# The transposes of the gathered expert rows: written as ordinary matmuls with a tile position

## The chip, the cores and the metric

The kernel runs on one core of one Trainium2 chip. The metric is the device time in microseconds (us), taken on that core; the smaller, the better. Five engines work side by side and meet at semaphores: TensorE (PE in the profile, its weight loads are shown apart as PEld), VectorE (DVE), ScalarE (ACT), GpSimd (POOL) and SyncE (SP), which here does nothing but issue transfers. "Name q" (SPq, DVEq) is the sequencer of an engine.

## The reference, cut to what matters

One layer of a decoder is computed for 256 prompt tokens and 8 sample tokens, 264 rows in all, in float32: a norm, one input projection, retention and block-sparse attention, an output projection, and then a mixture of 32 experts, of which each token uses two. The change lies in that last part:

```
def hier_moe(h, w_rg, b_rg, w_re, b_re, w_gate, w_up, w_down):
    ...
    a = jnp.einsum('bld,edf->blef', h, w_gate)
    u = jnp.einsum('bld,edf->blef', h, w_up)
    act = jax.nn.silu(a) * u * combine.astype(h.dtype)[..., None]
    return jnp.einsum('blef,efd->bld', act, w_down)
```

The model width is 1024, an expert's width is 256, so each expert has three matrices of 1 MB.

## The kernel before, in words

The kernel is written engine by engine, each with its own program in a fixed order. From 0 to about 485 us of the profiled execution it does the mixers and the projections. Then the router follows: a long row of small VectorE operations that finds two experts per token and writes a table of row numbers for each expert (32 rows, `CAP`, for each). From about 506 us the experts run in the order of their numbers, e = 0 to 31.

What TensorE does for the experts:

- `pair_x(p)` calls `x_tr` (line 1166) for a pair of experts, 2p and 2p + 1. GpSimd has gathered 64 rows of 1024 numbers from memory into one half of `rows_b` (`xg[0]` on partitions 0 to 63, `xg[1]` on 64 to 127; line 605). `x_tr` turns them: for each of 8 values of k, it takes 64 rows by 128 columns with a stride of 8 numbers (`k:DM:KT`) and writes 128 by 64 into `zps[0]` (line 1176). VectorE then copies and scales all 512 columns into `xgT` (`x_copy`, line 1713, tile `gain`).
- `gate_up(e)` (line 1187): 32 matmuls, in four column tiles of the array that work side by side, into `nps`.
- ScalarE and VectorE make the hidden row (lines 815 and 1720, tile `qdT`), `h_tr(e)` (line 1198) turns it with two ordinary matmuls against the identity.
- `quad_down(q, half)` (line 1210): the down projection of four experts at once, and then the rows are added back (lines 1225 and 1229).

In the loop over e, TensorE's order is: `gate_up(e)`; for even e the next pair's `x_tr`, of pair e/2 + 1; for e from 5 with e % 4 in (1, 2) a `quad_down`; `h_tr(e)`; for e % 4 = 2 the turn of the selection matrix (line 874); then what is due of the additions. So `x_tr` of pair 0 stands ahead of everything, that of pair 1 between `gate_up(0)` and `h_tr(0)`, that of pair 4 between `gate_up(6)` and the second `quad_down` of the first four experts. There are 16 calls of `x_tr`. A loop for experts with more than 32 rows follows the main one.

Weights: SyncE issues them in program order. There are 7 sets of buffers (`SETS`), filled ahead. `gate_up_in(e)` for e = 7 and up waits for `gate_up(e - 7)` (`e_GU`), and `down_in(e)` waits for the `quad_down` that read the buffer (`e_D`); the queue is in order, so a wait for `e_D` also holds what stands behind it. The downs of the last four experts are issued last.

Of the kernel before, what the change touches and what calls it, by code (L numbers as in the profile page):

```python
# [23 lines left out]
DM = 1024  # L24
KT = DM // P
# [12 lines left out]
CAP = 32  # L38
# [136 lines left out]
def build(nc, x_prompt, x_sample, cache_k, cache_v, state_ret, page_table, norm_mix, w_in, w_ret_o, w_att_o,  # L175
# [3 lines left out]
    with ctx:  # L179
# [3 lines left out]
        def pb(name, shape):  # L183
            return ctx.enter_context(nc.psum_tensor(name, shape, F32))
# [79 lines left out]
        xg = [rows_b[2 * CAP * i:2 * CAP * (i + 1), :] for i in range(2)]  # L264
# [53 lines left out]
        zps = [pb(f"zps{i}", [P, 512]) for i in range(2)]  # L318
# [5 lines left out]
        def cc(name, rows=P):  # L324
            a, b = COL[name]
            return cst[0:rows, a:b]

        ident, ones, upper = cc("ident"), cc("ones"), cc("upper")
# [541 lines left out]
        def _(pe):  # L870
            pe.wait_ge(s_ident, 16)

            def tr(out, in_, rows):
                return pe.transpose(out, in_, ident[0:rows, 0:rows])  # L874
# [13 lines left out]
            for t, r in enumerate(ROWS):  # L888
                mm = pe.matmul(bps[:, P * t:P * t + r], st[0:r, 9 + t:10 + t].to_broadcast([r, P]), ident[0:r, 0:r],
                               start=True, stop=True)  # L890
# [122 lines left out]
            for m in range(2 * N_IN):  # L1013
# [20 lines left out]
                if m == 63:  # L1034
                    pe.wait_ge(d_N, 1)
                    pe.wait_ge(r_N, 2 * RH)
                    for j in range(2):
                        mm = tr(nps[0][:, P * j:P * (j + 1)], ydec[:, P * j:P * (j + 1)], P)
# [55 lines left out]
            for h in range(AH):  # L1094
                c, hc = h // 4, h % 4
                mm = pe.matmul(mps[:, NB * h:NB * (h + 1)], vo[:, P * hc:P * (hc + 1)], ident[:, 64 * c + h:64 * (c + 1):AH],
                               start=True, stop=True)
# [18 lines left out]
            for n in range(N_O):  # L1116
                for fb in range(2):
                    m = 80 + 2 * n + fb
                    k = 2 * n + fb
# [12 lines left out]
            for t, r in enumerate(ROWS):  # L1132
                mm = tr(bps[0:r, 512 + 64 * t:512 + 64 * t + G + NE], lgs[:, P * t:P * t + r], G + NE)
            mm.then_inc(t_log, 1)
            pe.wait_ge(t_oh, 1)
            for t in range(3):
                for u in range(t + 1):
                    lhs = ones[0:ROWS[u], :] if u < t else upper[0:ROWS[u], :]
                    mm = pe.matmul(mps[:, NE * t:NE * (t + 1)], lhs, oh[0:ROWS[u], u, :], start=(u == 0), stop=(u == t))
# [12 lines left out]
            for t, r in enumerate(ROWS):  # L1152
                mm = pe.matmul(mps[0:NE, 512:513], oh[0:r, t, :], ones[0:r, 0:1], start=(t == 0), stop=(t == 2))
# [12 lines left out]
            def x_tr(par, x_value, copied, picked, rows):  # L1166

                if copied is not None:
                    pe.wait_ge(e_Tc, copied)
                if picked is not None:  # L1170
                    pe.wait_ge(e_pickTc, picked)
                pe.wait_ge(x_in2[par], x_value)
                pe.sem_inc(past_wait, 1)
                for k in range(KT):
                    at = slice(2 * CAP * par, 2 * CAP * par + rows)
                    mm = pe.transpose(zps[0][:, 2 * CAP * k:2 * CAP * k + rows], xg[par][0:rows, k:DM:KT], ident[at, at])  # L1176
                mm.then_inc(e_T, 1)

            def gate_up(par, x, b, x_copied, landed):
# [43 lines left out]
            def add_rows(t, q, half, rows):  # L1223

                return pe.matmul(accs[t][:, 512 * half:512 * (half + 1)], pickT[q % 2][0:rows, P * t:P * (t + 1)],
                                 ysb[0:rows, 512 * half:512 * (half + 1)], start=False, stop=True, skip_group_check=True)
# [26 lines left out]
            def pair_x(p):  # L1253
                x_tr(p % 2, 16 * (p // 2 + 1), p if p >= 1 else None, (p - 1) // 2 if p >= 3 else None, 2 * CAP)
# [50 lines left out]
            with pe.If(extra > 0):  # L1305
                with pe.Fori(0, XT // 2) as j:
                    for a in range(2):
                        x_tr(0, j * 32 + 16 * (a + NPAIR // 2 + 1), j * 2 + (a + NPAIR), j * 2 + (a + NQUAD), CAP)
                        gate_up(0, xgT[0], a, j * 2 + (a + NPAIR + 1), j * 32 + 32 * (-(-NE // SETS) + 1))
                        h_tr(0, j * 2 + (a + NE + 1))  # L1310
                        pick_turn(0, CAP, j * 2 + (a + NQUAD + 1), j * 2 + (a + NPAIR + 1))
                        pe.wait_ge(e_Sc, j * 4 + (2 * a + 2 * NQUAD))
                        for half in range(2):
                            if half:
                                pe.wait_ge(e_Dc, j * 4 + (2 * a + 2 * NQUAD + 1))
                            down(zps[1], 0, [(a, j * 16 + 16 * (-(-NE // SETS) + 1))], half, j * 2 + (a + NE + 1))
                        pe.wait_ge(e_pickTc, j * 2 + (a + NQUAD + 1))
                        pe.wait_ge(e_Dc, j * 4 + (2 * a + 2 * NQUAD + 2))
                        pe.sem_inc(past_wait, 1)
                        for half in range(2):  # L1320
                            for t in range(2):
                                mm = add_rows(t, 0, half, CAP)
                            if half:
                                mm.then_inc(e_C, 1)
                            sample_rows((zps, nps)[half][1], 0, half, CAP)
# [491 lines left out]
```

## Time and profile before

| | us |
|---|---|
| median of 3 runs | 747.92 (746.74 to 750.33) |
| the profiled execution, its own time | 747.92 |
| its span, first to last instruction | 746.0 |
| TensorE busy in the span | 642.1 (86%) |
| VectorE busy | 282.6 (38%) |
| ScalarE busy | 149.0 (20%) |
| data moved by the transfers | 242.86 MB, mean 326 GB/s |

The profiled execution is the median one, and its time is 1.9 us more than its span; both are used as they are. A row of instructions gives a line, an engine, an operation, out<-in by the program's names, shapes, and a count; a bracket gives the idle time of the engine before it and whose end ended it. In the profile a matmul has one record or two; how many is read from the counts.

### The profile page before, as it was taken

The page shows a single profiled execution, that of the slowest core. Times are in us where ns is not written, and L with a number is a line of the kernel's source. Part 1 is how long each engine was busy: PE and PEld are TensorE (multiplying, and loading weights), DVE is VectorE, ACT ScalarE, POOL GpSimd, SP SyncE. Part 2 cuts the span into 40 slices and gives each one's busy share as a digit, 9 for nine tenths or more (in the row PEclk, how much of TensorE's full clock was granted, in tenths as well). Part 3 has the DMA queues.
Part 4 walks back from the last instruction along what each step waited for, and adds up shares of the span by engine and source line. Part 5 has one row for each costly group of instructions (what it writes and reads, how often), then busy time and mean ns, then how long its engine had stood idle before and what let it go on. Part 6 is the DMA issues. An engine that isn't in the chain of part 4 may idle for free.

```text
span 746.0 us, 13519 instructions
## 1 busy us (share of the span) xinstructions
PE 642.1 (86%) x4941; PEld 453.5 (61%) x4941; DVE 282.6 (38%) x1552; ACT 149.0 (20%) x425; POOL 100.9 (14%) x136
## 2 busy tenths in 40 slices
PE   5999999799999688899898999936998996669674
PEld 3888888687888466655432887725754563445431
DVE  3003856978888377610000122264314221111103
ACT  3334324323235112110010000120111111101013
POOL 1455207320000123200000000002010100000000
PEclk9999999899999979999999999957799999897998
DMA  9938998999999888958999889685999999999971
GB/s 307 282 115 309 344 360 277 311 342 382 339 311 338 318 269 279 385 211 305 388 408 386 286 314 418 256 337 198 378 358 384 392 375 401 394 391 403 414 281 74
DMA packets 94901, 242.86 MB, mean 326 GB/s; under 512 B 8834, under 2 KB 54530, under 8 KB 86514
## 3 DMA queue, kind: packets, MB, share of 16 engines
q1 hardware_dynamic: 58050, 193.51, 68.9%
q10 hardware_dynamic: 31200, 31.39, 12.8%
q0 software_dynamic: 5584, 17.08, 7.1%
q8 instruction: 41, 0.67, 0.4%
q14 instruction: 26, 0.21, 0.1%
HBM read 234.88 MB, written 9.11 MB: 327 GB/s over the span
## 4 chain that ended last, share of the span: by engine, by line
PE 61%; DMA 22%; DVE 11%; SPq 2%; issue 2%; ACT 1%; DVEq 0%; ACTq 0%; POOLq 0%
PE zps L903 33%; PE nps L1187 6%; PE nps L1061 5%; DVE kall L1377 4%; DMA ring_all<-in_w_up 3%; DMA headT<-in_w_up 3%; DMA kall<-in_w_up 3%; DMA out<-rows_a 3%; DMA ring_all<-in_w_ret_o 3%; PE zps L1210 2%; DMA kall<-in_cache_k 2%; DMA gain<-v_rows 2%; PE nps L874 2%; PE zps L1176 2%; DMA hT<-in_w_down 1%
## 5 line engine op out<-in xcount | busy, mean ns | idle before, releaser
L903 PE MATMUL zps<-hT,ring_all 128*128 128x264 f32 x1152 | 273.5, 393 | 1.6 <-DVE hT L1558 1.0
L903 PEld LDWEIGHTS zps<-hT,ring_all 128*128 128x128 f32 x1152 | 217.8, 193 | 45.3 <-issue 4.8
L1377 DVE CUSTOM_DVE_ANT_0 kall<-kall,qb 128x128 f32<-128x128 f32 x512 | 128.9, 319 | 67.1 <-DMA kall<-in_cache_k 64.3
L903 PE MATMUL zps<-headT,ring_all 128*128 128x264 f32 x256 | 58.5, 388 | 3.7 <-DMA ring_all<-in_w_ret_o 2.3
L605 POOL DMA_INDIRECT rows_b<-h_rows,tidx_i x16 | 15.1, 941 | 343.4 <-DVEq L1646 195.0
L903 PEld LDWEIGHTS zps<-headT,ring_all 128*128 128x128 f32 x256 | 48.1, 190 | 14.8 <-issue 4.8
L1061 PE MATMUL nps<-ring_all,zret 128*64 128x512 f32 x224 | 51.8, 599 | 3.2 <-DMA ring_all<-in_cache_v 3.2
L1720 DVE TENSOR_TENSOR qdT<-qdT,nps 128x64 f32<-128x64 f32 x32 | 7.1, 221 | 102.0 <-ACT qdT L815 101.7
L1377 DVE DVE_READ_ACCUMULATOR2_ANT scores<- 128x1 f32 x512 | 41.6, 81 | 0.0
L1545 DVE TENSOR_TENSOR hT<-zps,zatt 128x264 f32<-128x264 f32 x8 | 3.5, 433 | 93.7 <-PE zps L903 93.5
L1187 PE MATMUL nps<-ring_all,gain 128*32 128x128 f32 x640 | 24.8, 313 | 13.2 <-DMA ring_all<-in_w_up 12.2
L815 ACT ACTIVATE qdT<-nps 128x64 f32<-128x64 f32 x32 | 7.1, 223 | 144.8 <-PE nps L1187 144.8
L1061 PEld LDWEIGHTS nps<-ring_all,zret 128*64 128x64 f32 x224 | 14.7, 136 | 32.2 <-issue 23.1
L1736 DVE TENSOR_TENSOR xs<-xs,zps 8x512 f32<-8x512 f32 x15 | 10.1, 675 | 62.5 <-PE zps L1229 62.5
L1187 PEld LDWEIGHTS nps<-ring_all,gain 128*32 128x32 f32 x640 | 21.4, 127 | 16.6 <-issue 15.2
L542 POOL TENSOR_TENSOR zt<-zt,cst 128x264 f32<-128x264 f32 x24 | 18.2, 757 | 88.6 <-ACT zret L696 88.6
L649 ACT ACTIVATE zt<-zps 128x264 f32<-128x264 f32 x32 | 12.4, 388 | 79.8 <-PE zps L903 78.0
L1210 PE MATMUL zps<-ring_all,scores 128*32 128x512 f32 x72 | 22.8, 648 | 0.8 <-DVE xs L1736 0.8
L1198 PEld LDWEIGHTS nps<-cst,qdT 64*64 64x64 f32 x128 | 6.7, 135 | 26.7 <-issue 26.1
L1176 PE MATMUL zps<-cst,rows_b 64*128 64x64 f32 x128 | 17.5, 280 | 4.9 <-DMA rows_b<-h_rows,tidx_i 4.9
L694 ACT ACTIVATE zt<-zps 128x264 f32<-128x264 f32 x24 | 9.3, 389 | 55.9 <-PE zps L903 55.9
L1198 PE MATMUL nps<-cst,qdT 64*64 64x64 f32 x128 | 10.9, 246 | 11.1 <-DVE qdT L1720 11.1
(365 smaller groups left out, 814.3 us busy)
## 6 DMA issues: line engine op xcount, KB each, us to landing
kall<-in_cache_k SPq DMA_DIRECT2D x64, 512.0 KB, 6.9
ring_all<-in_cache_v SPq DMA_DIRECT2D x56, 512.0 KB, 7.8
ring_all<-in_w_in ACTq DMA_DIRECT2D x26, 1024.0 KB, 11.4
ring_all<-in_w_gate SPq DMA_DIRECT2D x10, 1024.0 KB, 21.3
ring_all<-in_w_up SPq DMA_DIRECT2D x10, 1024.0 KB, 24.1
ring_all<-in_w_down SPq DMA_DIRECT2D x8, 1024.0 KB, 11.9
ring_all<-in_w_in SPq DMA_DIRECT2D x6, 1024.0 KB, 13.4
kall<-in_w_gate SPq DMA_DIRECT2D x5, 1024.0 KB
```

Of the source, the lines that this page charges most:

```text
L542: pool.tensor_tensor(zt[m % 2][:, :], zt[m % 2][:, :], cst[:, a:a + T], ALU.mult)
L605: pool.indirect_dma_start(out=rows, out_offset=None, in_=h2_rows, in_offset=bass.IndirectOffsetOnAxis(ap=col, axis=0), bounds_check=T - 1, ...
L649: return act.activation(out, in_, ACT.Copy)
L874: return pe.transpose(out, in_, ident[0:rows, 0:rows])
L903: mm = pe.matmul(zps[m % 2][:, 0:T], w[:, k, P * fb:P * (fb + 1)], rhs[:, k, :], start=(k == 0), stop=(k == KT - 1))
L1061: mm = pe.matmul(nps[0][64 * c:64 * (c + 1), :], pw[:, 512 * p + 64 * b:512 * p + 64 * (b + 1)], pages[:, DM * k + 512 * c:DM * k + 512 * ...
L1176: mm = pe.transpose(zps[0][:, 2 * CAP * k:2 * CAP * k + rows], xg[par][0:rows, k:DM:KT], ident[at, at])
L1187: mm = pe.matmul(nps[par][CAP * q:CAP * (q + 1), 0:P].rearrange("p (a f) -> p a f", a=2), x[:, 2 * CAP * k:2 * CAP * k + CAP], w[:, :, k, ...
L1198: mm = pe.matmul(nps[par][at, 256:256 + 64], hid[par][at, :], ident[at, at], start=True, stop=True, tile_position=(64 * h, 64 * h))
L1210: mm = pe.matmul(bank[CAP * i:CAP * (i + 1), 0:512], acT[q % 2][:, 64 * i + CAP * f:64 * i + CAP * (f + 1)], down_w[b].rearrange("p (f n) ...
L1377: ins = v.tensor_tensor_reduce(kh, kh, qb[b % 2][:, P * h:P * (h + 1)], 1.0, 0.0, ALU.mult, ALU.add, scores[:, pg, AH * b + h:AH * b + h + 1])
L1736: v.tensor_tensor(at, at, bank[0:NB, :], ALU.add).then_inc(e_Sc, 1)
```

## The change

`pe.transpose` in `x_tr` becomes `pe.matmul` with the same output, the same stationary operand (the gathered rows), the same moving operand (a 64 by 64 identity), `start` and `stop` set, and the tile position written out: row 0 for even pairs, row 64 for odd ones, column 0. In the built program the two instructions have the same shapes, the same tile size of 64 rows by 128 columns and the same tile position; the mark for the transpose mode is gone. No instruction is added, removed or moved on any engine, and the semaphores stay as they are. The identity times the rows gives the rows turned, by arithmetic in place of a move.

```diff
@@ -1173,7 +1173,8 @@
                 pe.sem_inc(past_wait, 1)
                 for k in range(KT):
                     at = slice(2 * CAP * par, 2 * CAP * par + rows)
-                    mm = pe.transpose(zps[0][:, 2 * CAP * k:2 * CAP * k + rows], xg[par][0:rows, k:DM:KT], ident[at, at])
+                    mm = pe.matmul(zps[0][:, 2 * CAP * k:2 * CAP * k + rows], xg[par][0:rows, k:DM:KT], ident[at, at],
+                                   start=True, stop=True, tile_position=(2 * CAP * par, 0))
                 mm.then_inc(e_T, 1)
```

## Rows read from the trace of the kernel before

**Rows 1.** Chain of waits that ended last, by engine, share of the span.
```profile
PE 61%; DMA 22%; DVE 11%; SPq 2%; issue 2%; ACT 1%; DVEq 0%; ACTq 0%; POOLq 0%
```

**Rows 2.** Stretches: length, busy PE, PEld, DVE, ACT, POOL; granted clock, DMA share, GB/s.
```profile
546.00:616.00 70.00, 64.10 (x942) 37.63 (x942) 19.48 (x64) 8.34 (x30) 5.37 (x6) 0.98 1.02 389
616.00:706.00 90.00, 64.10 (x901) 39.93 (x901) 11.78 (x25) 8.30 (x29) 3.04 (x4) 0.87 1.02 401
706.00:730.00 24.00, 18.11 (x228) 8.08 (x221) 3.04 (x7) 3.30 (x10) 0.00 (x0) 1.00 0.73 273
```

**Rows 3.** SyncE's issues of expert weights: start, us, line, tile.
```profile
511.88 0.34 SPq L452 DMA_DIRECT2D ring_all<-in_w_gate  x1
...
531.90 0.43 SPq L452 DMA_DIRECT2D zret<-in_w_up  x1
543.20 0.38 SPq L456 DMA_DIRECT2D ring_all<-in_w_down  x1
...
553.95 2.49 SPq L452 DMA_DIRECT2D ring_all<-in_w_up  x1
567.78 0.38 SPq L456 DMA_DIRECT2D scr<-in_w_down  x1
```

**Rows 4.** The page's DMA issues: KB each, median us from issue to landing.
```profile
ring_all<-in_w_up SPq DMA_DIRECT2D x10, 1024.0 KB, 24.1
```

**Rows 5.** The same view as rows 2, in stretches of 2 us.
```profile
484.00:486.00 2.00, 1.65 (x8) 0.52 (x7) 1.79 (x6) 0.45 (x2) 0.00 (x0) 1.00 0.56 111
486.00:488.00 2.00, 0.34 (x3) 0.20 (x3) 1.79 (x12) 0.07 (x1) 0.00 (x0) 0.85 1.03 420
...
508.00:510.00 2.00, 1.45 (x28) 1.35 (x32) 0.49 (x1) 0.00 (x0) 0.93 (x1) 0.50 0.01 4
...
518.00:520.00 2.00, 1.56 (x28) 1.22 (x20) 1.62 (x11) 0.22 (x1) 0.00 (x0) 1.00 1.09 266
...
522.00:524.00 2.00, 2.00 (x26) 1.88 (x29) 0.00 (x0) 0.39 (x1) 0.00 (x0) 0.50 1.02 422
...
542.00:544.00 2.00, 2.00 (x25) 0.81 (x21) 0.01 (x1) 0.75 (x3) 0.94 (x1) 1.00 0.42 150
```

**Rows 6.** TensorE in order of time, 506 to 532 us: start, us, instruction, idle before.
```profile
506.58 1.11 PE L1176 MATMUL zps<-cst,rows_b 64*128 64x64 f32 x8 [4.91 <-DMA rows_b<-h_rows,tidx_i]
508.55 3.26 PE L1187 MATMUL nps<-ring_all,gain 128*32 128x128 f32 x64 [0.86 <-DVE gain L1713]
511.74 1.10 PE L1176 MATMUL zps<-cst,rows_b 64*128 64x64 f32 x8
...
516.58 1.96 PE L1187 MATMUL nps<-kall,gain 128*32 128x128 f32 x64
518.46 1.09 PE L1176 MATMUL zps<-cst,rows_b 64*128 64x64 f32 x8
520.92 0.33 PE L1198 MATMUL nps<-cst,qdT 64*64 64x64 f32 x4 [1.36 <-DVE qdT L1720]
...
523.09 3.64 PE L1187 MATMUL nps<-zdec,gain 128*32 128x128 f32 x64
...
531.40 1.09 PE L1176 MATMUL zps<-cst,rows_b 64*128 64x64 f32 x8
```

**Rows 7.** VectorE in order of time, 530 to 532 us.
```profile
530.62 0.36 DVE L1692 TENSOR_TENSOR zret<-cst,zret 128x192 f32<-128x192 f32 x1
531.80 0.22 DVE L1720 TENSOR_TENSOR qdT<-qdT,nps 128x64 f32<-128x64 f32 x1 [0.82 <-ACT qdT L815]
```

**Rows 8.** TensorE, other small matmuls, in order of time.
```profile
324.12 0.71 PE L874 MATMUL bps<-cst,zret 64*128 64x64 f32 x8
```

**Rows 9.** The same view: ordinary matmuls with 128 stationary columns.
```profile
412.15 1.85 PE L1096 MATMUL mps<-cst,zret 128*128 128x8 f32 x16
...
495.50 2.90 PE L1139 MATMUL mps<-zret,cst 128*128 128x32 f32 x12 [9.04 <-DVEq L1619]
```

**Rows 10.** The page's groups: busy us, mean ns of one, idle before.
```profile
L1176 PE MATMUL zps<-cst,rows_b 64*128 64x64 f32 x128 | 17.5, 280 | 4.9 <-DMA rows_b<-h_rows,tidx_i 4.9
L1198 PE MATMUL nps<-cst,qdT 64*64 64x64 f32 x128 | 10.9, 246 | 11.1 <-DVE qdT L1720 11.1
```

## The prediction, as put on record

> **What bounds the kernel now.** I read the chain of waits first. TensorE holds 61% of it and the transfers 22% [rows 1], but these are shares over stages, so the stages come next. The change acts only from 506 us on, in the experts. The stretches [rows 2] show there: from 546 to 616 us the transfer engines are at a share of 1.02 with 389 GB/s, from 616 to 706 us at 1.02 with 401 GB/s. In the second stretch TensorE is busy only 64.1 of 90 us. So from 546 to 706 us the weights' arrival sets the pace, and a slower TensorE costs nothing there as long as SyncE still issues in time. From 706 us the end is a fixed row of steps (the last weights land, `gate_up(30)`, a `quad_down`, the last downs), and the last `x_tr` lies ahead of it.
>
> What decides is therefore when the transfers have nothing to do between 501 and 546 us. The issues [rows 3] tell it: the weights of e = 7 go out at 511.88 us, when `gate_up(0)` ends; the queue then issues until 531.90 us and stands until 543.20 us, where it waits for the second `quad_down`. At 508 to 510 us the transfer share is 0.01, at 542 to 544 us it is 0.42 [rows 5]. The transfers run dry twice, both times because TensorE has not freed buffers. After 543.20 us all the rest of the weights flows at a fixed rate. So the end moves by as much as the `quad_down` before 543.20 us moves, and by nothing else.
>
> That also needs SyncE's later waits for TensorE to have cover. The issue at 567.78 us follows one at 553.95 us [rows 3], and a transfer of this kind lands 24.1 us after its issue [rows 4], so about 578 us: 10 us of cover. Up to there two more `x_tr` calls lie, at most some 2 us.
>
> **The cost of one `x_tr`.** The counts come first [rows 10]. L1198 is an ordinary float32 matmul, two per expert for 32 experts, 64 in all, and the profile has 128 records: two for each matmul. L1176 has 16 x 8 = 128 transposes and 128 records: one each. After the change I expect 256 records, each with a weight load of 128 columns.
>
> The price of such a record: L1096 is an ordinary matmul with 128 stationary columns and only 8 moving ones; 16 records take 1.85 us at full clock, 0.116 us each [rows 9]. L1139 has the same load and 32 moving columns at the half clock: 12 records in 2.90 us, 0.242 us each [rows 9]. So one changed `x_tr` is 16 x 0.116 = 1.86 us at full clock against 1.09 us now, **0.8 us more**. At half clock it is 16 x 0.242 = 3.87 us against 1.11 us [rows 6], **2.8 us more**. That the transposes took 1.11 and 1.09 us at either clock says they are not bound by TensorE's clock; the ordinary ones are.
>
> Bounds for the strided read, which no ordinary matmul of the trace has: eight contiguous transposes of the same shape take 0.71 us [rows 8], the eight strided ones 1.09 us. If the stride costs nothing beside the slower ordinary load, 0.116 us per record stands (a block cannot be under 1.86 us by these rows; the low end would be no gain at all over the present 1.09 us). If the stride multiplies it, it is 0.116 x 1.09/0.71 = 0.18 us, 2.8 us per block, 1.8 us more than now. I take the low price: the strided transposes come to 0.136 us per record, close to 0.116, as if both took a column at about the same pace.
>
> **The calls before 543.20 us, one by one** [rows 6].
> - Pair 0, at 506.58 us, clock at half: +2.8 us. Nothing covers it; VectorE's copy and `gate_up(0)` wait for it, and SyncE's issue at 511.88 us with them. Behind it the gate-up is as cold as before (3.26 us).
> - Pair 1, 511.74 us, full clock: `h_tr(0)` stands right behind it, +0.8 us.
> - Pair 2, 518.46 us: `h_tr(2)` behind it waits 1.36 us for VectorE, which is in its small operations on tile counts. +0.8 us fits in: 0.
> - Pair 3, 531.40 us: +0.8 us, `h_tr(4)` follows at once.
> - Pair 4, before the `quad_down`, full clock: +0.8 us.
>
> Sum without any change of clock: 2.8 + 0.8 + 0 + 0.8 + 0.8 = **+5.2 us**.
>
> **The clock.** It is at 1.00 (2.4 GHz) at 518 us and at 0.50 (1.2 GHz) from 522 us [rows 5]. What TensorE did before: the transposes of pair 2, 1.36 us of waiting, one `h_tr`. The price stands behind it: `gate_up(3)` takes 3.64 us, `gate_up(2)` with the same 64 records took 1.96 us [rows 6]. It also fell after 484 to 486 us, where TensorE was busy 1.65 of 2 us but mostly with transposes [rows 5]. So transposes seem not to keep the clock up, and the changed pair 2 puts 1.9 us of ordinary matmuls in just that place. If the clock stays, `gate_up(3)` saves 1.7 us, the four small tile-base records behind it (4 x 0.126) 0.5 us. `gate_up(4)` would also save 1.7 us, but VectorE's table chain ends at 530.98 us and the hidden row came at 531.80 us [rows 7]: only 0.8 us can be taken, and the remaining 0.9 us of cover swallows pair 3's 0.8 us. Sum: 2.8 + 0.8 + 0 + 0 + 0.8 - 1.7 - 0.5 - 0.8 = **+1.4 us**.
>
> The Trainium skill, "TensorE: Matmul & The Clock Gate", section "Part 4: PE-mode transpose", says that the full clock does not engage for transpose mode since it does not count as activity in the same way. By that rule the clock stays up and the sum is the +1.4 us one; the rows at 484 us and 518 us agree. Another page speaks against the change: "Perfetto Trace Analysis", section "Transposes", wants logical transposes done as transposes and not as standard matmuls. By it each block is dearer, which the count of records in this trace bears out; it is the direction of every block's price above.
>
> **Rivals.**
> - A, my forecast: blocks dearer by 0.8 us, clock held at 521 us: 747.9 + 1.4 = 749.3 us. Chance 0.50.
> - B, slower: the clock falls anyway. The place is 520 to 532 us; before it TensorE still waits for VectorE and then does the three turns of line 874, which stay transposes, and everything has moved by 3.6 us. Then +5.2 us, 753.1 us. A and B lie 3.8 us apart (3.0 us of clock gain and pair 3's 0.8 us); once 2.3 us of that is lost, the sum is over 3.7 us, 0.5% of the time. For it: the clock fell at other waits. Against: 0.8 us of waiting is left, not 1.36. Chance 0.22.
> - C, slower: the strided ordinary load is multiplied, 1.8 us per block. Pair 0 +2.8, pair 1 +1.8, pair 2 +0.4 beyond its cover, pair 3 +0.9 beyond its cover, pair 4 +1.8, less 3.0 of clock: +4.7 us, 752.6 us; with the clock lost too, over 755 us. Chance 0.08.
> - D, faster: pair 0's ordinary matmuls bring the clock up ahead of `gate_up(0)`, which then takes 1.96 in place of 3.26 us, and the block itself runs partly at full clock (+1.8 in place of +2.8). Sum 1.4 - 1.3 - 1.0 = -0.9 us, 747.0 us. Against: at 508 to 510 us, with the gate-up running, the clock was still 0.50 [rows 5]. Chance 0.10; of these 0.03 for a gain over 3.7 us, if later cold stretches went too.
> - E, nothing: the instruction is executed as before, with one record each and 1.09 us a block, or the transfers did not stand at 543 us for TensorE's sake. 747.9 us. Chance 0.10.
>
> **How the numbers follow.** A measurement of this kernel tells about 0.5% (3.7 us) from no change. Predicted is A's 749.3 us. Within 0.5% are A nearly whole (0.48), D (0.07) and E (0.10), together 0.65. Slower are B, C and A's upper tail, 0.32. Faster 0.03. The range reaches down over D's 747.0 to 746.6 us and up over B's 753.1 to 754.0 us; left out are C's upper part and D's luck.
>
> **What would show it.** L1176 with 256 records; a block of about 1.9 us, the first near 3.9 us. The issue that was at 511.88 us at about 514.7 us. The clock at 1.00 from 522 to 530 us and `gate_up(3)` at 1.96 us (A), or 0.50 and 3.64 us (B). The issue that was at 543.20 us at +1.4 us (A) or +5.2 us (B), and the end of the span moved by the same amount; the transfer share from 546 to 706 us still 1.0. I am wrong if the end moves by something else than that issue: then the late stretch isn't bound by the weights' arrival. I am wrong on the price if blocks in the late stretch are far from 1.9 us.

## The result, and the profile after

The changed kernel takes 773.48 us (median of 4 runs, 769.08 to 775.98) against 749.12 us before (746.74 to 752.0): a ratio of 1.0317, 95% interval 1.0255 to 1.0379. That is 19 to 28 us slower; 1.4 us were forecast and the range ended at 754.0 us. The profiled execution took 770.15 us, with a span of 768.3 us against 746.0. Here and below medians are of all runs, while ratios and intervals are of fast-state runs alone, against the kernel before run beside the one in question (its median was 746.96 to 748.06 us in the experiments).

The page after, chain of waits by engine, then the costliest of its groups that answer to [rows 10]:

```profile
PE 73%; DMA 15%; DVE 7%; ACT 2%; issue 2%; SPq 1%; ACTq 0%; DVEq 0%; POOLq 0%
L1176 PE MATMUL zps<-cst,rows_b 64*128 64x64 f32 x256 | 64.6, 407 | 5.1 <-DMA rows_b<-h_rows,tidx_i 5.1
L1176 PEld LDWEIGHTS zps<-cst,rows_b 64*128 64x128 f32 x256 | 62.1, 331 | 8.5 <-issue 8.5
```

There are 256 records as expected, but they keep TensorE busy for 64.6 us where the 128 of before took 17.5: 47.1 us more, for 22.3 us more of span. TensorE's part of the chain went from 61% [rows 1] to 73%.

TensorE after, in order of time, as [rows 6]:

```profile
505.77 4.04 PE L1176 MATMUL zps<-cst,rows_b 64*128 64x64 f32 x16 [5.11 <-DMA rows_b<-h_rows,tidx_i]
510.67 3.64 PE L1188 MATMUL nps<-ring_all,gain 128*32 128x128 f32 x64 [0.86 <-DVE gain L1714]
514.24 4.02 PE L1176 MATMUL zps<-cst,rows_b 64*128 64x64 f32 x16
...
518.60 3.38 PE L1188 MATMUL nps<-ring_all,gain 128*32 128x128 f32 x64
...
523.01 1.95 PE L1188 MATMUL nps<-kall,gain 128*32 128x128 f32 x64
524.89 4.07 PE L1176 MATMUL zps<-cst,rows_b 64*128 64x64 f32 x16
...
531.43 3.64 PE L1188 MATMUL nps<-zdec,gain 128*32 128x128 f32 x64
```

Each block is 4.0 us, not 1.9, at half clock (the first) and at full clock alike. The other 13 blocks all lie between 3.99 and 4.07 us. The lines are one higher from 1187 on, since the change is a line longer.

The issues of SyncE after, as [rows 3]:

```profile
514.37 0.34 SPq L452 DMA_DIRECT2D ring_all<-in_w_gate  x1
...
538.41 0.43 SPq L452 DMA_DIRECT2D zret<-in_w_up  x1
556.14 0.38 SPq L456 DMA_DIRECT2D ring_all<-in_w_down  x1
...
566.74 2.77 SPq L452 DMA_DIRECT2D ring_all<-in_w_up  x1
589.78 0.38 SPq L456 DMA_DIRECT2D scr<-in_w_down  x1
...
593.66 0.84 SPq L452 DMA_DIRECT2D zdec<-in_w_up  x1
620.95 0.38 SPq L456 DMA_DIRECT2D ring_all<-in_w_down  x1
```

And the stretches after (columns as in [rows 2]: length, busy PE, PEld, DVE, ACT, POOL, granted clock, DMA share, GB/s):

```profile
516.00:518.00 2.00, 2.00 (x10) 2.00 (x9) 0.00 (x0) 0.00 (x0) 0.00 (x0) 1.00 0.88 356
518.00:520.00 2.00, 2.00 (x34) 1.72 (x37) 1.53 (x7) 0.22 (x1) 0.93 (x1) 0.54 1.01 426
...
552.00:554.00 2.00, 2.00 (x10) 2.00 (x9) 0.00 (x0) 0.00 (x0) 0.00 (x0) 1.00 0.03 8
...
618.00:620.00 2.00, 2.00 (x14) 0.39 (x8) 0.23 (x1) 0.00 (x0) 0.93 (x1) 0.50 0.09 16
...
546.00:616.00 70.00, 68.60 (x819) 46.00 (x810) 16.74 (x61) 7.46 (x26) 3.74 (x4) 0.90 0.83 315
...
640.00:706.00 66.00, 64.29 (x814) 43.70 (x810) 11.44 (x25) 7.44 (x26) 3.74 (x4) 0.97 1.02 388
```

The issue that ended the first dry spell went from 543.20 to 556.14 us, 12.9 us later. Then the transfers run dry a second time: the issue that was at 594.79 us stands at 620.95 us, and the transfer share is 0.09 just before it. From 640 us on the transfers are full again (1.02). So there are two losses, 12.9 us and the rest of the 22.3 us. Before, the issue of the same place and the last one ahead of it stood here:

```profile
578.77 2.19 SPq L452 DMA_DIRECT2D zdec<-in_w_up  x1
594.79 0.38 SPq L456 DMA_DIRECT2D ring_all<-in_w_down  x1
```

The executions begin the experts at slightly different times (501.7 to 508.4 us in the profiles here), so below the moves are counted from the start of the first `x_tr` block. Before, the issues of e = 7, of e = 10, the restart (543.20), the one at 594.79 and the end lie 5.3, 20.2, 36.6, 88.2 and 239.4 us behind it; after, 8.6, 29.4, 50.4, 115.2 and 262.5 us.

How much transfer time is lost can be read in three stretches that begin 0, 40 and 75 us behind the first block and end at 120 us; first before, then after (columns as above):

```profile
506.58:546.58 40.00, 34.85 (x673) 27.43 (x674) 15.22 (x63) 5.10 (x19) 4.67 (x5) 0.81 0.83 298
546.58:581.58 35.00, 30.68 (x364) 16.34 (x365) 10.86 (x45) 3.48 (x12) 1.87 (x2) 0.95 1.02 398
581.58:626.58 45.00, 42.01 (x672) 25.19 (x664) 9.29 (x20) 6.30 (x22) 3.74 (x4) 1.00 1.02 382
```
```profile
505.77:545.77 40.00, 37.25 (x509) 33.59 (x513) 12.48 (x54) 2.62 (x11) 3.74 (x4) 0.72 0.68 265
545.77:580.77 35.00, 34.31 (x419) 22.15 (x415) 5.78 (x16) 4.09 (x14) 1.87 (x2) 0.95 0.74 279
580.77:625.77 45.00, 44.29 (x508) 28.86 (x507) 12.32 (x48) 4.48 (x15) 2.80 (x3) 0.85 0.82 308
```

The share is lower by 0.15, 0.28 and 0.20, over 40, 35 and 45 us: 6.0 + 9.8 + 9.0 = 24.8 us of transfers, against an end that is 23.1 us later, counted from the first block. The time in which the transfer engines had too little to do accounts for the loss.

### The profile page after: what moved, and what is told of

The parts are those of the page before. It is cut to its first block, busy times and chain, and to the rows that moved or that the text cites. A ratio compares the mean times of both kernels' runs of the same rounds, so it can differ in the third digit from the quotient of the medians.

```text
span 768.3 us, 13775 instructions
## 1 busy us (share of the span) xinstructions
PE 694.2 (90%) x5069; PEld 501.4 (65%) x5069; DVE 282.8 (37%) x1552; ACT 149.0 (19%) x425; POOL 100.9 (13%) x136
## 4 chain that ended last, share of the span: by engine, by line
PE 73%; DMA 15%; DVE 7%; ACT 2%; issue 2%; SPq 1%; ACTq 0%; DVEq 0%; POOLq 0%
PE zps L903 34%; PE nps L1188 8%; PE zps L1176 8%; PE nps L1061 5%; PE zps L1211 4%; DVE kall L1378 3%; DMA kall<-in_w_up 3%; DMA out<-rows_a 3%; DMA ring_all<-in_w_ret_o 3%; DMA gain<-v_rows 2%; PE nps L874 2%; PE bps L1226 2%; DMA hT<-in_w_down 1%; PE zps L874 1%; PE zps L1230 1%
## 5 line engine op out<-in xcount | busy, mean ns | idle before, releaser
L1176 PE MATMUL zps<-cst,rows_b 64*128 64x64 f32 x256 | 64.6, 407 | 5.1 <-DMA rows_b<-h_rows,tidx_i 5.1
L1176 PEld LDWEIGHTS zps<-cst,rows_b 64*128 64x128 f32 x256 | 62.1, 331 | 8.5 <-issue 8.5
L1714 DVE TENSOR_TENSOR gain<-zps,fT 128x512 f32<-128x512 f32 x16 | 11.1, 691 | 54.2 <-PE zps L1176 54.2
L1211 PE MATMUL zps<-ring_all,scores 128*32 128x512 f32 x72 | 27.7, 741 | 0.8 <-DVE xs L1737 0.8
L649 ACT ACTIVATE zt<-zps 128x264 f32<-128x264 f32 x32 | 12.4, 388 | 80.7 <-PE zps L903 78.8
```

Of the source, the lines that this page charges most:

```text
L649: return act.activation(out, in_, ACT.Copy)
L1176: mm = pe.matmul(zps[0][:, 2 * CAP * k:2 * CAP * k + rows], xg[par][0:rows, k:DM:KT], ident[at, at], start=True, stop=True, tile_position= ...
L1211: mm = pe.matmul(bank[CAP * i:CAP * (i + 1), 0:512], acT[q % 2][:, 64 * i + CAP * f:64 * i + CAP * (f + 1)], down_w[b].rearrange("p (f n) ...
L1714: v.tensor_tensor(xgT[par].rearrange("p (k s) -> p k s", k=KT)[:, :, 0:rows], zps[0][:, :].rearrange("p (k s) -> p k s", k=KT)[:, :, 0:row ...
```

## The experiments

Theory M after this reading: the load of strided columns is what an ordinary float32 matmul pays for, and the loss reaches the end only through SyncE's waits for TensorE in the early and middle experts. Rival S: the ordinary mode in a 64-row tile is slow as such. Rival on the second half: every block counts alike.

**Contiguous columns, ordinary matmuls.** ScalarE writes the normed rows with their columns already in `x_tr`'s order, for which it reads with the stride; the reads of `x_tr` become contiguous and the result stays the same.

```diff
-                link(act.activation(h2n[t][0:r, :], xs[0:r, t, :], ACT.Copy, scale=st[0:r, 9 + t:10 + t]))
+                link(act.activation(h2n[t][0:r, :].rearrange("p (k c) -> p k c", k=KT),
+                                    xs[0:r, t, :].rearrange("p (c k) -> p k c", k=KT), ACT.Copy, scale=st[0:r, 9 + t:10 + t]))
...
-                    mm = pe.matmul(..., xg[par][0:rows, k:DM:KT], ident[at, at],
+                    mm = pe.matmul(..., xg[par][0:rows, P * k:P * (k + 1)], ident[at, at],
```

> Changed kernel, but ScalarE writes the rows to memory with their columns already in the order in which x_tr takes them, so that each of the 8 ordinary matmuls reads 128 contiguous columns. Theory M (the ordinary float32 load pays for the stride: 0.238 us per record strided, and two records per matmul): records of about 0.112 to 0.116 us apart, a block of 1.8 to 2.0 us in place of 4.0, no stretch of dry transfers at 616 to 626 us, and a time 1.4 to 5.2 us above before, so 750 to 754 us. Rival S (the ordinary mode in a tile of 64 rows is slow by itself, whatever the stride): records still 0.238 us apart, a block of 4.0 us, 770 to 776 us.

Measured: 754.74 us (10 runs), ratio 1.0092, interval 1.006 to 1.0123. TensorE of this kernel, in order of time:

```profile
507.03 3.64 PE L1177 MATMUL zps<-cst,rows_b 64*128 64x64 f32 x16 [5.35 <-DMA rows_b<-h_rows,tidx_i]
...
515.02 2.00 PE L1177 MATMUL zps<-cst,rows_b 64*128 64x64 f32 x16
...
526.58 1.95 PE L1189 MATMUL nps<-zdec,gain 128*32 128x128 f32 x64
...
535.61 3.32 PE L1189 MATMUL nps<-headT,gain 128*32 128x128 f32 x54
```

Its stretches (columns as above):

```profile
522.00:524.00 2.00, 2.00 (x40) 1.80 (x31) 1.61 (x11) 0.22 (x1) 0.00 (x0) 1.00 0.95 252
...
536.00:538.00 2.00, 2.00 (x46) 1.94 (x42) 0.00 (x0) 0.00 (x0) 0.21 (x1) 0.50 1.04 422
```

A block is 2.00 us at full clock and 3.64 us at half. S falls: same mode, same tile, half the time. This kernel is close to the one that the prediction described, with nearly the price that it used, and it follows the steps for a while: the issue of e = 10 lies 21.6 us behind the first block, 1.4 us later than before, where the forecast's terms up to there give 2.8 + 0.8 - 1.7 = 1.9 us; the clock is at 1.00 over `gate_up(3)`, now 1.95 us. Then a new cold spell comes at 535 us, `gate_up(5)` takes over 3.3 us, and the restart is at 41.5 us, 4.9 us late. That this is near case B's 5.2 us is chance: B has its fall at 520 to 532 us. So also at the right price the forecast of 1.4 us does not hold; this kernel loses 6.9 us (4.5 to 9.2). The reordering itself is not the reason: ScalarE's three copies take 2.13 to 2.17 us each in place of 1.15, but the first block comes only 0.4 us later behind the norm (line 800), and the next kernel has the same reordering.

**Contiguous columns, transposes.** The same two edits on the kernel before.

> The kernel before, with the same re-ordered rows: transposes that read 128 contiguous columns. Theory M: the stride also costs the transposes, a block of 0.71 us (as the eight contiguous ones of line 874) in place of 1.09; the end moves by at most the four uncovered blocks ahead of the issue at 543.2 us, 4 x 0.4 = 1.6 us earlier, so 747.5 to 749.1 us, same within the measurement. Rival S: a block of 1.09 us as before, no change at all. If ScalarE's strided read is slow, the router's stage gets longer and it is slower by that.

Measured: 748.99 us (12 runs), ratio 1.0016, interval 0.9986 to 1.0046: no difference that can be told. TensorE of this kernel:

```profile
507.27 1.11 PE L1177 MATMUL zps<-cst,rows_b 64*128 64x64 f32 x8
514.05 0.71 PE L1177 MATMUL zps<-cst,rows_b 64*128 64x64 f32 x8
```

At full clock the block is 0.71 us in place of 1.09: the stride costs the transposes too. At half clock it is 1.11 us and nothing is gained. Two more rows of this kernel matter for the clock, `gate_up(3)` and `gate_up(4)`:

```profile
517.98 1.96 PE L1188 MATMUL nps<-zdec,gain 128*32 128x128 f32 x64
520.88 1.95 PE L1188 MATMUL nps<-zret,gain 128*32 128x128 f32 x64
```

Both run at full clock (1.00 from 510 to 526 us), though the block ahead of `gate_up(3)` is made of transposes. So the held clock of the kernel with ordinary contiguous matmuls can't be put down to their mode: with the same reordering the transposes have it too, and the next cold spell falls on `gate_up(5)` in both. The restart is 34.1 us behind the first block, 2.5 us earlier than before, but from there to the last downs' issue it takes 173.6 us against 170.8, so in this execution the gain is used up in the stretch at full transfer share. Why is not settled; the medians show no gain either.

**Other strides.** The changed kernel with a column stride of 2, 4 and 3 numbers. The columns are then others than the expert weights expect, so the experts' part of the result is another, with the same work.

```diff
-xg[par][0:rows, k:DM:KT]
+xg[par][0:rows, 256 * (k // 2) + k % 2:256 * (k // 2) + 256:2]
```
```diff
-xg[par][0:rows, k:DM:KT]
+xg[par][0:rows, 512 * (k // 4) + k % 4:512 * (k // 4) + 512:4]
```
```diff
-xg[par][0:rows, k:DM:KT]
+xg[par][0:rows, min(384 * (k // 3), 640) + k % 3:min(384 * (k // 3), 640) + k % 3 + 382:3]
```

> Changed kernel with a column stride of 2 numbers in place of 8 (the columns then meet the wrong rows of the expert weights, so the experts' part of the result is another; the work is the same). Theory M in the form 'any stride halves the rate': records 0.238 us apart, block 4.0 us, about 770 us. Form 'graded by stride': records between 0.112 and 0.238 us apart, near 0.14, block 2.3 us, about 755 us. Rival S: 0.238 us whatever the stride.

> The same with a column stride of 4 numbers (again other columns, the same work). 'Any stride': records 0.238 us apart, block 4.0 us, about 770 us. 'Graded': about 0.18 us apart, block 3.0 us, about 762 us. Rival S: 0.238 us.

> Changed kernel with a column stride of 3 numbers, 12 bytes (other columns, the last blocks overlap, the same work; the experts' part of the result is another). With stride 2 the records stood 0.118 us apart, with stride 4 0.233 us. If the price steps at 16 bytes: 0.118 to 0.125 us, about 750 us. If it is graded between 8 and 16 bytes: 0.17 to 0.18 us, about 757 us. If all over 8 bytes pays in full: 0.233 us, about 768 us.

A full-clock block of each, TensorE in order of time; first stride 2, then 3, then 4:

```profile
517.91 2.09 PE L1176 MATMUL zps<-cst,rows_b 64*128 64x64 f32 x16
```
```profile
521.16 3.00 PE L1176 MATMUL zps<-cst,rows_b 64*128 64x64 f32 x16
```
```profile
522.38 3.99 PE L1176 MATMUL zps<-cst,rows_b 64*128 64x64 f32 x16
```

| stride, numbers (bytes) | block, us | middle distance of two records' starts, us | time, us (one run unless a median) |
|---|---|---|---|
| 1 (4) | 2.00 | 0.112 | 754.74 (median) |
| 2 (8) | 2.09 | 0.118 | 751.89 |
| 3 (12) | 3.00 | 0.174 | 758.03 |
| 4 (16) | 3.99 | 0.233 | 768.35 |
| 8 (32) | 4.02 | 0.238 | 773.48 (median) |

From 2 to 4 the distance is 0.058 to 0.059 us times the stride; from 4 to 8 it hardly grows. Of the forms that were on record, "any stride pays in full" and "a step at 16 bytes" fall; it is graded up to 16 bytes, and 32 bytes cost hardly more than 16. The first, half-clock block is 3.64 us for strides 1 and 2, 3.65 us for 3 and 3.97 us for 4: the short strides depend on the granted clock, at 16 and 32 bytes the block is the same at either level. What holds it there is not shown. It is not the reading of such columns as such, since the transposes read the same columns at 32 bytes with 0.111 us from record to record (0.063 us contiguous, at full clock); the ordinary matmuls go from 0.112 to 0.238 us. Both modes pay for the stride, the ordinary one by a larger factor.

**Which blocks count.** The block is ordinary for some pairs only:

```diff
+                    if ordinary:
+                        mm = pe.matmul(...)
+                    else:
+                        mm = pe.transpose(...)
...
-                x_tr(p % 2, ..., 2 * CAP)
+                x_tr(p % 2, ..., 2 * CAP, p < 5)
```

and `p >= 5`, `p >= 9` and `5 <= p < 9` for the others.

> Only the x_tr blocks of pairs 0 to 4 are ordinary matmuls, the other 11 are transposes as before. Theory M (two spells of dry transfers, the first set by the blocks ahead of the issue that was at 543.2 us and is now at 556.1): that issue moves by about 12 us and the rest follows as before, so +10 to +13 us, 757 to 761 us. Rival C (the clock or the sheer sum of busy time, all blocks alike): 5/16 of the loss of the changed kernel, +7 to +8 us, 754 to 755 us.

> Only pairs 5 to 15 are ordinary, pairs 0 to 4 are transposes. My prediction's claim (from 546 us on all is hidden behind the weights' arrival): no change, 747 to 749 us. Theory M (each block 2.9 us dearer eats the 10 us of cover that the transfers have in front of SyncE's waits, and a second dry spell appears at 600 to 625 us): +6 to +12 us, 754 to 760 us. Rival 'all blocks alike': 11/16 of the loss, +16 us, 764 us.

> Only pairs 9 to 15 are ordinary matmuls, 9 transposes as before. Theory M (the loss comes where SyncE's waits for TensorE outlast the transfers already queued: the issues that were at 543, 568 and 595 us; behind them the queue holds some 24 us of transfers): all 7 dearer blocks are hidden behind the weights' arrival, 747 to 750 us, same. Rival 'all blocks alike': 7/16 of the loss, +10 us, 757 us.

> Only pairs 5 to 8 are ordinary. Theory M: these four blocks lie ahead of the waits for TensorE that were at 568 and 595 us, with about 10 us of transfers queued as cover; they carry all of the loss that pairs 5 to 15 had together (+9 us), less what the blocks of pairs 9 to 11 add: +4 to +9 us, 752 to 757 us. Rival 'all blocks alike': 4/16, +6 us. Together with e7 it decides: by M nearly all of the loss of pairs 5 to 15 is here and none in the last seven, by the rival 4 parts here and 7 parts there.

| ordinary blocks | median, us | ratio to before, interval | restart, later by | issue that was at 594.79, later by |
|---|---|---|---|---|
| pairs 0 to 4 | 762.42 | 1.0201, 1.0127 to 1.0275 | 18.8 | 19.9 |
| pairs 5 to 15 | 756.50 | 1.0130, 1.0058 to 1.0201 | 1.0 | 12.1 |
| pairs 5 to 8 | 753.59 | 1.0072, 1.0036 to 1.0107 | -0.2 | 13.3 |
| pairs 9 to 15 | 750.79 | 0.9993, 0.9957 to 1.0029 | 0.3 | 0.3 |
| all | 773.48 | 1.0317, 1.0255 to 1.0379 | 13.8 | 27.0 |

The two right columns are in us, in the profiled executions, from the first block. Seven dearer blocks at the end cost nothing; four in the middle cost 0.7%. "All alike" falls: by it the last seven would cost 10 us. The early five cost as much as 2.0%, a little more than expected; its profiled execution had more cold spells than that of the fully changed one (the clock was low from 487 to 521 us and over two spells up to 549 us), so its 18.8 us is no clean size for five blocks. The two halves' losses add up, 2.0% and 1.3% to the 3.2% of the whole, within their intervals. The lost transfer time, counted in the same three stretches as above, goes with the lateness of the end in each profiled execution, to some 4 us: 21.1 us lost and 17.9 us later for pairs 0 to 4, 7.5 and 11.3 for pairs 5 to 15, 8.9 and 7.3 for pairs 5 to 8, 0.0 and 3.6 for pairs 9 to 15 (whose median is not later).

With pairs 5 to 8 alone, issues of SyncE and stretches:

```profile
576.17 0.47 SPq L456 DMA_DIRECT2D ring_all<-in_w_down  x1
604.71 0.38 SPq L456 DMA_DIRECT2D ring_all<-in_w_down  x1
```
```profile
598.00:600.00 2.00, 2.00 (x10) 2.00 (x10) 0.00 (x0) 0.00 (x0) 0.00 (x0) 1.00 0.02 8
600.00:602.00 2.00, 2.00 (x13) 1.28 (x17) 0.69 (x1) 0.00 (x0) 0.10 (x1) 0.76 0.00 0
```

With pairs 9 to 15 alone, the same two views:

```profile
594.87 0.38 SPq L456 DMA_DIRECT2D ring_all<-in_w_down  x1
```
```profile
546.00:616.00 70.00, 64.21 (x879) 39.34 (x883) 18.57 (x62) 8.07 (x29) 4.65 (x5) 0.95 1.02 393
616.00:706.00 90.00, 82.00 (x951) 54.87 (x943) 12.00 (x26) 8.42 (x31) 3.72 (x4) 0.87 1.02 398
```

For the clock, `gate_up(3)` and `gate_up(4)` of the kernel with pairs 5 to 8, whose instructions up to there are those of the kernel before:

```profile
519.70 3.31 PE L1191 MATMUL nps<-zdec,gain 128*32 128x128 f32 x64
...
523.97 1.95 PE L1191 MATMUL nps<-zret,gain 128*32 128x128 f32 x64
```

In the profiled execution of the kernel before both took 3.64 us. The cold spells are thus not the same from one execution to the next, with the same instructions ahead of them.

With pairs 5 to 8 the transfers stand at 0.00 to 0.02 ahead of the late issue; with pairs 9 to 15 they are at 1.02 all through, and TensorE only fills idle time (82.0 us busy of 90 where it was 64.1 [rows 2]).

**Is it the length of the block, or something else in it?** Once the transposes are done four times over, once the contiguous ordinary matmuls twice:

```diff
-                for k in range(KT):
+                for k in [*range(KT)] * 4:
```
```diff
-                for k in range(KT):
+                for k in [*range(KT)] * 2:
```

> The kernel before with the 8 strided transposes of each x_tr done four times over (same result): a block of 32 x 0.111 = 3.6 us, nearly as long as the changed one's 4.0, but in transpose mode. If only the block's length counts: 0.86 of the loss, +18 to +21 us, 765 to 768 us, whatever the clock does. If ordinary strided matmuls do something more to the kernel than take time: clearly less than +18 us.

> The kernel with re-ordered rows and contiguous ordinary matmuls, each x_tr done twice over: 32 records x 0.112 us, a block of 3.8 us, as long as the changed one's, but with TensorE's array at work twice as densely. If only the length counts: +18 to +22 us, 765 to 769 us. If the fall of the clock that follows nearly each block of the changed kernel is a part of its loss, the clock stays up here between 546 and 650 us and the loss is smaller, +10 to +16 us, 757 to 763 us.

The blocks at full clock, first the transposes four times over, then the contiguous ones twice:

```profile
513.26 3.80 PE L1176 MATMUL zps<-cst,rows_b 64*128 64x64 f32 x32
```
```profile
503.16 7.05 PE L1177 MATMUL zps<-cst,rows_b 64*128 64x64 f32 x32 [5.44 <-DMA rows_b<-h_rows,tidx_i]
...
543.37 3.78 PE L1177 MATMUL zps<-cst,rows_b 64*128 64x64 f32 x32
```

The first gives 765.24 us, ratio 1.0266 (1.0182 to 1.0349), which is 0.84 of the changed kernel's loss. From a block of 3.6 us 0.86 was expected; from the 3.8 us that it took, 2.7 us more than before against 2.9 us, it would be 0.92. The interval holds both. So within the noise a block of that length costs what the changed one costs, with transposes as well (19.7 us of transfer time lost, the end 18.5 us later). The second gives 767.98 us, ratio 1.0249 (1.0156 to 1.0342). The lower loss that a held clock was to bring did not show: the clock stayed low up to 530.7 us, the first two blocks took 7.05 and 7.09 us, and that may have eaten what later spells at full clock gave. How much of the changed kernel's loss is the clock's stays open.

## Why the prediction was wrong, step by step

- **"I take the low price": this is the step that failed.** The count of two records per matmul held. The price of a record was taken from contiguous loads, 0.116 us, with 0.18 us as the upper end; measured is 0.238 us. The argument was that 0.136 us per strided transpose lies close to 0.116, "as if both took a column at about the same pace". The contiguous kernel shows 0.112 us, so for contiguous loads the price was right, and the stride doubles it. The upper end failed too: it scaled by 1.09/0.71 = 1.5, from whole blocks of transposes. From record to record the transposes' factor is 0.111/0.063 = 1.8, and also that falls short of the ordinary matmuls' 0.238/0.112 = 2.1: a factor was carried over from one mode to the other. Rival C was the right mechanism with a block of 2.8 us in place of 4.0, and it had a chance of 0.08. The price alone is not the whole miss: with contiguous columns and the price right, the loss is 6.9 us (4.5 to 9.2), not 1.4 us.
- **"That the ordinary ones are bound by TensorE's clock"** holds for the contiguous block (2.00 and 3.64 us) and not for the strided one (4.02 and 4.04 us). So pair 0 came out near the 3.87 us forecast for the wrong reason.
- **The calls before 543.20 us.** Pair 0 moved the issue of e = 7 by 3.3 us (2.8 forecast). Pair 2's cover of 1.36 us and pair 3's 0.9 us were sized for 0.8 us and are overrun by 2.9 us. Step by step, from the first block: the issue of e = 7 is 3.3 us later, that of e = 10 9.2 us (pairs 1 and 2, and `gate_up(1)` at half clock), that of e = 11 only 7.3 us, and the restart 13.8 us (pairs 3 and 4, +6.4 us). That this is near 5 x 2.9 = 14.6 us is in part a balance: cover and clock took off what other cold spells added.
- **"If the clock stays, `gate_up(3)` saves 1.7 us".** The clock did not stay. It fell at 518.2 us, at the end of the second block (514.24 to 518.26 us), and `gate_up(1)` took 3.38 us; `gate_up(3)` took 3.64 us again. `gate_up(4)` did run at full clock, in 1.96 us where it had taken 3.64 us, which gave back 1.8 us at the issue of e = 11:

```profile
536.03 1.96 PE L1188 MATMUL nps<-zret,gain 128*32 128x128 f32 x64
```

  The argument for this term was weak. The prediction reads 484 to 486 us as "mostly with transposes", but there the transposes of line 874 keep TensorE busy for 0.59 us and the ordinary matmuls of line 1112 for 1.24 us (the stretch for one line alone, first 874, then 1112: length, busy PE, PEld, granted clock, transfer share, GB/s):

```profile
484.00:486.00 2.00, 0.59 (x4) 0.26 (x3) 1.00 0.56 111
484.00:486.00 2.00, 1.24 (x4) 0.26 (x4) 1.00 0.56 111
```

  The Trainium skill, "TensorE: Matmul & The Clock Gate", section "Part 4: PE-mode transpose", says that transpose mode does not count as activity in the same way. The runs do not bear out what the prediction drew from it: the clock also fell during the second block of ordinary strided matmuls, and it was held over `gate_up(3)` behind contiguous transposes (1.96 us) as behind contiguous ordinary matmuls (1.95 us). With the transposes repeated four times it fell at 516.2 us, toward the end of the second block (513.3 to 517.1 us). What decides a cold spell here stays open, and it was one reading of one execution that the term of 3.0 us rested on.
- **"A slower TensorE costs nothing there"** (546 to 706 us) was right only with its condition, and the condition broke at the real price. The cover was worked out for one of SyncE's waits, 10 us against 2 blocks of 0.8 us. The wait that ended at 594.79 us was left out: by the same working its cover was 578.77 + 24.1 - 594.79 = 8.1 us, an estimate from the rows above, with four blocks ahead of it. Pairs 5 to 8 take 4 x 2.9 = 11.7 us, and the transfers ran dry. Behind that the claim holds: the last seven blocks cost nothing.
- **"The end moves by as much as the `quad_down` before 543.20 us moves, and by nothing else"** fails by that second dry spell: 13.8 us there, 23.1 us at the end, both from the first block.
- The advice of the Trainium skill, "Perfetto Trace Analysis", section "Transposes", to do a transpose as a transpose, is borne out: 1.09 us against 4.02 us for the same block, and 0.71 us against 2.00 us with contiguous columns.

## What to carry to other kernels

Before a price is taken over from another instruction, its access pattern must agree, not only its shape and mode: here the same ordinary float32 load costs 0.112 us contiguous and 0.238 us at 32 bytes of stride. When work is said to be hidden behind transfers, write down the cover in us at each wait of the issuing queue, and check it against the upper end of the price times the number of blocks ahead of it; it was four blocks at a doubled price against a cover of 8 to 10 us that turned "hidden" into a loss. And a fall of the clock that one execution shows is not yet a property of the instructions ahead of it: before a term is built on it, the same place should be read in a second execution.

## What the runs showed that was not expected

The time of a 128-column ordinary load grows in proportion to the stride from 8 to 16 bytes (0.118, 0.174, 0.233 us) and then stays (0.238 us at 32 bytes), and at 16 and 32 bytes it no longer depends on TensorE's clock. The same columns cost a transpose 0.063 us contiguous and 0.111 us at 32 bytes, so mode and stride can't be priced apart from each other. A block of strided ordinary matmuls, during which TensorE counts as busy without a gap, ended with a fall of the granted clock: 1.00 at 516 to 518 us and 0.54 at 518 to 520 us, with TensorE busy 2.00 of 2.00 us in both.
